# A two-layer encoder: the second layer's memory keys and values computed early, during the first layer, and kept in one buffer slot

### What is the reference?

```python
h = x
for l in range(2):
    h = h + hybrid_mixer(rms_norm(h, g_mix[l]), w_in[l], w_out[l], ...)
    h = h + memory_cross_attention(rms_norm(h, g_ca[l]), rms_norm(mem, g_mem[l]), wq[l], wkv[l], wo[l])
    h = h + hierarchical_moe(rms_norm(h, g_moe[l]), ...)      # 32 experts, top 2
return rms_norm(h, g_final)

def memory_cross_attention(xn, mn, wq, wkv, wo):
    q = xn @ wq                            # 4 heads of 256
    k, v = split(mn @ wkv, 2)              # wkv is 1024 x 2048
    p = softmax(q k^T / 16)
    return (p v) @ wo

def expert_block(xblk, eid):               # xblk: the tokens of this expert
    return (silu(xblk @ w1[eid]) * (xblk @ w3[eid])) @ w2[eid]
```

### Which lines change?

The memory is normalised once, in the first layer, and evicted twice, with each layer's gain; the second copy (`memT1`) lies over constants that the expert phase does not use, is also stored to memory, and the constants are loaded again at the boundary. The second layer's `wkv` comes in five parts. Three of 2 MB are put into the first layer's expert stream, ahead of expert matrices 0, 6 and 18; one of 1 MB is loaded at the boundary ahead of `w_in`, and the last, of 1 MB, late in the second layer's mixer. PE does the eight steps n of the work in the first layer's router (n=0), after the second hidden product of the first five pairs (n=1 to 5), around the norm at the boundary (n=6) and around the norm of the second layer's attention (n=7). The results stay in slot 3, so the first layer's expert stream goes round seven slots, and the second layer's mixer has three ring slots for its weights where it had four. The norm ahead of the attention starts on its first half as soon as that half of `h` is ready.

The diff, cut to its core:

```diff
+SLOTS_ALL = 8
+KEPT = 3
+PAIRS, QUADS = NE // 2, NE // 4
+OV_PAIR = 8
+KV_COLS = ((0, 512), (512, 512), (1024, 512), (1536, 256), (1792, 256))
+def freed_at(key):
+    kind, m = key
+    if kind == "kv":
+        return (2 * m, 2), ("kvx", 2 * m + 2)
+    i, c = m // 6, m % 6
+    if c < 2:
+        return (i, 0), ("x_w1", i + 1)
+    if c < 4:
+        return (i, 1), ("x_w3", i + 1)
+    return (i, c - 1), ("x_y", 2 * i + c - 3)
+def expert_stream(early, free_slots):
+    keys = [("x", m) for m in range(3 * NE)]
+    for place, j in reversed(early):
+        keys.insert(place, ("kv", j))
+    stands, stream = {}, []
+    for key in keys:
+        if len(stands) < len(free_slots):
+            s = free_slots[len(stands)]
+        else:
+            s = min(stands, key=lambda s: freed_at(stands[s])[0])
+        stream.append((key, s, stands.pop(s, None)))
+        stands[s] = key
+    return stream, sorted(stands, key=lambda s: freed_at(stands[s])[0]), stands
+STREAM0, _left, LAST0 = expert_stream(((0, 0), (6, 1), (18, 2)), (4, 5, 0, 6, 7, 1, 2))
+_a, _b, _c = [s for s in _left if s < 3]
+MIX_SLOT = ((0, 1, 2, 3, 0, 1, 2, 3, 0, 1, 2, 3, 4, 5, 0, 1, 2),
+            (_b, _c, _a, _b, _c, _a, _b, _c, _a, None, None, None, None, 4, 5, _c, _a))
+KV_SLOT = {3: _a, 4: _b}
+STREAM1, _, _ = expert_stream((), (_b, 4, 5, 6, 7, KEPT, _c, _a))
+STREAM = (STREAM0, STREAM1)
+SLOT = [{key: s for key, s, _ in st} for st in STREAM]
+HELD = [[key for key, _, _ in st].index(("x", 6 * OV_PAIR)) + len({s for _, s, _ in st}) - 3 for st in STREAM]
...
+    memT1 = K[:, LENT:].rearrange("p (a b) -> p a b", b=T)
+    memT1_kept = nc.dram_tensor("memT1_kept", [P, NK * T], F32, kind="Internal").ap()
...
     def turned_act(act, n, dstT, bank0, banks=4, chunks=(0, 1, 4, 5)):
         for k in chunks:
-            act.wait_ge(*past("turned", 4 * n + k // 2 + 1))
+            act.wait_ge(*past("turned", 4 * nth(n) + k // 2 + 1))
+            if n == 1:
+                act.activation(memT1[:, k, :], turned_chunk(k, bank0, banks), ACT.Copy, scale=gains[:, 4, k:k + 1])
             act.activation(dstT[:, k, :], turned_chunk(k, bank0, banks), ACT.Copy,
                            scale=gains[:, n, k:k + 1]).then_inc(S["turned_act"], 1)
...
+            for u, after in ((4, 2), (5, 4), (6, 6), (7, 8), (8, 11)):
+                sp.wait_ge(*past("proj", after))
+                w_in_load(sp, layer, u) if u < 7 else w_out_load(sp, layer, u)
+                if u == 7:
+                    sp.wait_ge(*past("mix_ready", 1))
+                    sp.dma_start(mem_sb, mem_v).then_inc(S["mem_in"], 16)
+            for u, after in ((9, 13), (10, 15)):
+                sp.wait_ge(*past("proj", after))
+                kv_load(sp, layer, MIX_SLOT[0][u], 512 * (u - 9), 512)
+        else:
+            sp.wait_ge(*past("kvx", 7, 0))
+            w_in_load(sp, layer, 2)
+            sp.dma_start(K[:, LENT:], a["const"][:, LENT:]).then_inc(consts_in, 16)
+            for u, after in ((3, 2), (4, 4), (5, 6), (6, 8), (7, 11), (8, 13)):
+                sp.wait_ge(*past("proj", after))
+                w_in_load(sp, layer, u) if u < 7 else w_out_load(sp, layer, u)
+            sp.wait_ge(*past("proj", 15))
+            kv_load(sp, 1, KV_SLOT[4], *KV_COLS[4])
+            sp.wait_ge(kept_out, 16)
+            sp.dma_start(slot(KV_SLOT[4])[:, UNIT // 2:], memT1_kept).then_inc(landed[KV_SLOT[4]], 16)
+        sp.wait_ge(*past("params", 16 * N_PARAMS[layer]))
         attention_loads(sp, layer)
...
     def mixer_pe(pe, layer):
+        if layer == 1:
+            kv_next_half(pe, 6, 0)
         norm_pe(pe, 0, xn, 0)
+        if layer == 1:
+            kv_next_half(pe, 6, 1)
         normed_T_ready(pe, 0)
...
+            sp.dma_start(memT1_kept, K[:, LENT:]).then_inc(kept_out, 16)
...
+        norm_squares(act, 2, h, prob.rearrange("p a b c -> p (a b c)").rearrange("p (a b) -> p a b", a=NT),
+                     lambda tt: past("mixed_added", 2 * tt + 2))
...
+        else:
+            kv_next_half(pe, 7, 0)
+            norm_pe(pe, 2, xn, 4)
+            kv_next_half(pe, 7, 1)
         normed_T_ready(pe, 2)
...
+            ready = (("kv", 8), ("q_proj", 2), ("q_proj", 4), ("att_o", 4), ("att_o", 4), ("att_out", 4), ("att_out", 4))
+        else:
+            ready = (("kvx", 8), ("q_proj", 2), ("q_proj", 4), ("att_o", 4), ("att_o", 4), ("att_o", 4), ("att_out", 4),
+                     ("att_out", 4))
+        for n, (name, count) in enumerate(ready):
+            sp.wait_ge(*past(name, count, 0 if name == "kvx" else layer))
+            stream_load(sp, layer, n)
+        experts_loads(sp, layer, len(ready), HELD[layer])
...
+    def stream_load(sp, layer, n):
+        (kind, m), s, before = STREAM[layer][n]
+        if before:
+            name, count = freed_at(before)[1]
+            sp.wait_ge(*past(name, count, layer))
+        if kind == "kv":
+            kv_load(sp, 1, s, *KV_COLS[m])
+        else:
+            i, c = m // 6, m % 6
+            matrix_load(sp, (w1_v, w3_v, w2_v)[c // 2], layer * NE + 2 * i + c % 2, s, landed[s])
...
-    def router_pe(pe):
+    def router_pe(pe, layer):
+        if layer == 0:
+            kv_next_keys(pe, 0, 0, range(NK))
+            kv_next_keys(pe, 0, 1, range(3))
         pe.wait_ge(*past("routed", 1))
         pe.matmul(ps[:, 6, 0:NE], C("before"), r_ea[:, 0, :], start=True, stop=True)
@@ -1572,9 +1706,11 @@
         pe.matmul(ps[:, 7, 0:NE], C("ones"), r_ea[:, 0, :], start=True, stop=False)
         pe.matmul(ps[:, 7, 0:NE], C("ones"), r_ea[:, 1, :], start=False, stop=True).then_inc(S["rank_mm"], 1)
+        if layer == 0:
+            kv_next_keys(pe, 0, 1, range(3, NK))
         pe.wait_ge(*past("sel", 2))
...
+        for u in (None, 0, 1):
+            s = KV_SLOT[3] if u is None else MIX_SLOT[1][u]
+            name, count = freed_at(LAST0[s])[1]
+            sp.wait_ge(*past(name, count))
+            if u is None:
+                kv_load(sp, 1, s, *KV_COLS[3])
+            else:
+                w_in_load(sp, 1, u)
...
+    KV_BANK = (2, 7, 7, 7, 7, 7, 5, 0)
+    def kv_next_w(pe, n):
+        part = n // 2 if n < 6 else n - 3
+        pe.wait_ge(*there((0, "mem" if part == 4 else "kv", part)))
+        s = SLOT[0][("kv", part)] if part < 3 else KV_SLOT[part]
+        cols = KV_COLS[part][1]
+        return slot(s)[:, 0:NK * cols].rearrange("p (k n) -> p k n", k=NK)
+    def kv_next_keys(pe, n, b, ks):
+        w, c0 = kv_next_w(pe, n), ((2 * n + b) % 4) * P
+        for k in ks:
+            ins = pe.matmul(ps[:, KV_BANK[n], b * T:(b + 1) * T], w[:, k, c0:c0 + P], memT1[:, k, :],
+                            start=(k == 0), stop=(k == NK - 1))
+        if b == 1 and k == NK - 1:
+            ins.then_inc(S["kvx"], 1)
+    def kv_next_values(pe, n):
+        w = kv_next_w(pe, n)
+        for k in range(NK):
+            ins = pe.matmul(ps[:, KV_BANK[n], :], memT1[:, k, (n % 2) * P:(n % 2 + 1) * P], w[:, k, :],
+                            start=(k == 0), stop=(k == NK - 1))
+        ins.then_inc(S["kvx"], 1)
+    def kv_next_half(pe, n, tt):
+        w = kv_next_w(pe, n)
+        m = memT1 if n == 6 else slot(KV_SLOT[4])[:, UNIT // 2:].rearrange("p (a b) -> p a b", b=T)
+        for k in range(NK):
+            ins = pe.matmul(ps[:, KV_BANK[n], tt * T:(tt + 1) * T], m[:, k, tt * P:(tt + 1) * P], w[:, k, :],
+                            start=(k == 0), stop=(k == NK - 1))
+        if tt == NT - 1:
+            ins.then_inc(S["kvx"], 1)
+    def kv_next_evac(act, n):
+        act.wait_ge(*past("kvx", n + 1, 0))
+        src = ps[:, KV_BANK[n], :]
+        if n < 4:
+            dst, src = kT1[:, 2 * n:2 * n + 2, :], src.rearrange("p (a b) -> p a b", a=2)
+        elif n < 6:
+            dst = vm1[:, n % 2, 0:512]
+        else:
+            dst, src = vm1[:, :, KV_COLS[n - 3][0] - D:KV_COLS[n - 3][0] - D + T], src.rearrange("p (a b) -> p a b", a=2)
+        act.activation(dst, src, ACT.Copy).then_inc(S["kvx_evac"], 1)
...
+            if layer == 0 and i < 5:
+                if i >= 2:
+                    pe.wait_ge(*past("x_added", 4 * (i // 2)))
+                if i > 0:
+                    pe.wait_ge(*past("kvx_evac", i + 1))
+                if i + 1 < 4:
+                    kv_next_keys(pe, i + 1, 0, range(NK))
+                    kv_next_keys(pe, i + 1, 1, range(NK))
+                else:
+                    kv_next_values(pe, i + 1)
+            if i == 0 and layer == 0:
+                pe.wait_ge(*past("kvx_evac", 1))
```

More of the change, by code:

```diff
@@ L62 @@
 N_CONST = _at
+LENT = CONST["rot"][0]
+assert N_CONST - LENT == NK * T
 ROWS = {}
@@ L81 @@
         (6, 0, 2, P), (6, 256, 1, P))
-PRE_SLOT = (0, 1, 2, 3, 0, 1, 2, 3, 0, 1, 2, 3, 4, 5, 0, 1, 2)
-EXPERT_SLOT = (3, 4, 5, 0, 6, 7, 1, 2)
-AROUND = len(EXPERT_SLOT)
+SLOTS_ALL = 8
[35 more added lines that the diff above has]
+HELD = [[key for key, _, _ in st].index(("x", 6 * OV_PAIR)) + len({s for _, s, _ in st}) - 3 for st in STREAM]
```

(130 more changed lines are left out.)

223 lines of the change are left out of this document (112 added, 111 removed).

### Where does the old version spend its time?

The page is one execution under the profiler, slowest core; times in us unless marked ns, Lnnn a source line. Parts: engine busy times, 40 slices in busy tenths (PEclk is TensorE's granted clock), DMA queues, the critical chain, the costliest instruction groups (busy, mean ns, idle before and its releaser), DMA issues. The chain is left out here.

```text
span 1574.0 us, 21202 instructions
## 1 busy us (share of the span) xinstructions
PE 1258.1 (80%) x9334; PEld 825.5 (52%) x9334; DVE 423.1 (27%) x936; ACT 275.8 (18%) x627; POOL 32.5 (2%) x42
## 2 busy tenths in 40 slices
PE   7999999987757667666599999998966766766665
PEld 6776658564434334334277766584633443443432
DVE  3574202252202202202144842022321022021022
ACT  3434101111101101101124241021110010010011
POOL 0210000000000000000003000000000000000000
PEclk9999999989878878979889999999998799798897
DMA  9415364359999999999952245535599999999995
GB/s 312 146 54 187 119 255 160 145 234 428 425 428 428 427 425 428 426 427 428 363 175 91 100 141 176 224 134 212 232 428 428 426 427 426 428 427 427 427 427 242
DMA packets 69851, 481.77 MB, mean 306 GB/s; under 512 B 12932, under 2 KB 17276, under 8 KB 45052
## 3 DMA queue, kind: packets, MB, share of 16 engines
q1 hardware_dynamic: 69756, 480.37, 75.0%
HBM read 479.30 MB, written 1.05 MB: 305 GB/s over the span
## 5 line engine op out<-in xcount | busy, mean ns | idle before, releaser
L1401 PE MATMUL ps<-ring,xnT 128*32 128x256 f32 x3072 | 252.3, 497 | 193.9 <-DMA ring<-in_moe_w 183.8
L1401 PEld LDWEIGHTS ps<-ring,xnT 128*32 128x32 f32 x3072 | 129.8, 138 | 318.2 <-issue 286.8
L928 PE MATMUL ps<-xnT,ring 128*128 128x256 f32 (+1 forms) x768 | 177.0, 390 | 2.0 <-ACT xnT L355 2.0
L928 PEld LDWEIGHTS ps<-xnT,ring 128*128 128x128 f32 (+1 forms) x768 | 144.9, 191 | 32.6 <-issue 6.0
L1690 DVE SCALAR_TENSOR_TENSOR arena<-arena,ps 128x256 f32<-128x256 f32 x32 | 13.5, 421 | 506.9 <-ACT arena L1629 506.9
L1420 PE MATMUL ps<-arena,xn 128*128 128x128 f32 x512 | 130.1, 411 | 4.0 <-DVE arena L1539 4.0
L1420 PEld LDWEIGHTS ps<-arena,xn 128*128 128x128 f32 x512 | 124.4, 334 | 16.4 <-issue 12.1
L1629 ACT ACTIVATE arena<-ps 128x256 f32<-128x256 f32 x32 | 12.3, 384 | 614.8 <-PE ps L1401 614.8
L1401 PE MATMUL ps<-arena,xnT 128*32 128x256 f32 x1024 | 74.7, 452 | 40.0 <-DMA arena<-in_moe_w 40.0
L1700 DVE COPY arena<-ps 32x256 f32<-32x256 f32 x128 | 54.3, 424 | 194.0 <-PE ps L1409 193.1
L1409 PE MATMUL ps<-ring,arena 128*32 128x256 f32 x1536 | 90.2, 386 | 13.3 <-ACT arena L1634 11.4
(11 more groups left out here) (263 smaller groups left out, 1092.6 us busy)
## 6 DMA issues: line engine op xcount, KB each, us to landing
ring<-in_moe_w SPq DMA_DIRECT2D x144, 2048.0 KB, 31.1
arena<-in_moe_w SPq DMA_DIRECT2D x48, 2048.0 KB, 31.2
ring<-in_w_in SPq DMA_DIRECT2D x10, 2048.0 KB, 9.5
ring<-in_ca_wkv SPq DMA_DIRECT2D x8, 2048.0 KB, 11.9
ring<-in_w_out SPq DMA_DIRECT2D x4, 2048.0 KB, 8.8
ring<-in_ca_wq SPq DMA_DIRECT2D x4, 2048.0 KB, 21.0
ring<-in_ca_wo SPq DMA_DIRECT2D x4, 2048.0 KB, 14.6
ring<-in_w_in SPq DMA_DIRECT2D x2, 1560.0 KB, 11.3
```

The lines of the kernel that those rows point to most:

```text
L928: ins = pe.matmul(ps[0:m, 4 + n % 2, b * T:(b + 1) * T], w[:, k, c0 + b * P:c0 + b * P + m], xnT[:, k, :], start=(k == 0), stop=(k == NK - 1))
L1401: ins = pe.matmul(out, lhs(e, k), half_of(s, k, fh), start=(k == 0), stop=(k == NK - 1))
```

### How long did it take before?

| What | Before |
|---|---|
| time, median of 3 runs (lowest to highest) | 1574.7 us (1573.67 to 1575.09) |
| profiled execution, time / span | 1575.76 / 1574.0 us |
| PE matmuls busy | 1258.1 us, 80% of the span |
| DMA queue of the weights | 480.37 MB, 75.0% of 16 engines |
| one expert matrix | 2048 KB, median 31.1 us from issue to landing |
| one unit of `wkv` | 2048 KB, median 11.9 us from issue to landing |

### What happened to the run time?

New time over old: 0.9848, so faster.

| | before | after |
|---|---|---|
| median (lowest to highest), 4 runs each | 1574.18 us (1572.96 to 1575.09) | 1549.74 us (1549.41 to 1551.75) |
| profiled execution, span | 1574.0 us | 1547.9 us |

The ratio of after to before is 0.9848, with a 95% interval of 0.9831 to 0.9865: 24.4 us faster, inside the stated range and 0.7 us from the stated time. The sum hit better than its terms did. The table cuts both profiled executions at the starts of the same instructions in the timeline (first expert product, last scatter product of an expert phase, first product of `w_in`, first product behind the mixer, first query product).

What follows compares the result with a forecast made beforehand. Transfers were taken to bound the expert phases, PE the second layer's mixer and attention. The terms -48.6 - 3 + 21 + 4 + 1 sum to -25.6 us, so about 1549 us, range 1542 to 1560.

Steps and rivals of the forecast that it cites:

- The attention: Second layer's attention: 55.6 us leave PE's path, about 7 stay, 48.6 us less; less work covers the norm, 1 us more.
- The early products: First layer's router and first five pairs: the six steps moved there fit into PE's idle time, costing nothing.
- The transfers: First layer's expert phase: four more units of 2.1 MB behind the stall, 19.7 us, taken as 21 for shorter rows.
- The boundary: Between the layers: w_in loads later and n=6 stands partly in PE's 3.86 us wait for the norm; 4 us more.
- The mixer: Second layer's mixer: loses the memory's transposes, 2.1 us, and about 1 us of waiting; 3 us less in the sum.
- The slower side: First five pairs: seven slots make transfers wait for PE, about 6 us lost in each, 1579 us; slower given 0.04.

### Why was the prediction right in its time and off in its terms?

**The main cause.** 48.4 us of TensorE's (PE's) products for keys and values left the second layer's attention, which runs at PE's pace, and the price was about 25 us of transfers in the first layer's expert phase, which runs at the pace of the transfers. The stretch from the first product behind the mixer to the first query product fell from 56.86 to 10.24 us. With 42 us of products of the same size put back into that stretch, and nothing else altered, the time rose from 1549.74 to 1589.32 us, above the 1574 us of before. The time of 1549.74 us against 1549 forecast is partly luck: the transfers cost 3.8 us more than forecast and the stretches ahead of it and the second expert phase, both set to 0, another 2.5, while the boundary cost 3.3 us less and the mixer gained 4.3 us more, of which some 1.7 us seem to belong to the profiled execution and not to the change (see the mixer below).

**The attention (48.6 us less, 1 us more for the norm): right.** 46.62 us were measured off the stretch from the first product behind the mixer to the first query product. PE was never idle there before (busy for 56.86 of 56.86 us), so each product taken out was worth its duration, less 1.1 us of waits that appeared around the norm (0.33 and 0.78 us). The window of the kernel before:

```profile
961.94:1018.80 56.86, 56.86 (x209) 38.24 (x208) 5.51 (x11) 7.50 (x14) 0.00 (x0) 1.00 0.72 258
```

It gives start and end, length, and first of the busy times that of PE. The second layer's remaining attention and router (96.06 to 95.90 us) and its expert phase (447.04 to 448.47 us, with 445.8 to 448.8 us in five variants of the same program) took nothing of note back.

**The early products fit into PE's idle time in the first layer: right in the pairs.** With three quarters of the products in the five pairs left out, 26 us of work, the first layer's expert phase was 470.35 us against 472.06. Ahead of them, with the first of the eight steps in its router, the change came 1.07 us later to the first expert product.

**The transfers (21 us more): the mechanism was right, the term too small; 24.83 us were measured.** Ahead of the phase every slot is full and the transfers stand still, so what counts is how many 2 MB units lie behind the stall: 88 before, 92 after, 4 x 4.91 us at 427 GB/s = 19.6 us. The forecast put 1.3 us on top for the shorter rows of `wkv`. With seven eighths of two of the early loads left out, the phase fell by 12.35 us; with the kept slot given back to the stream, by 8.45 us. A further 2.4 us of the growth is the restart: the first load behind the stall was now a part of `wkv`, and from 340 to 345 us the transfers ran at 244 GB/s, where they ran at 374 GB/s with the kept slot given back, and so an expert matrix first. The fourth unit, which takes an expert matrix's place ahead of the stall, is counted and was not tried by itself, and some 2.8 us of the 24.83 are left unexplained. The page "DMA: Bandwidth & Descriptors" of the Trainium skill puts the ceiling of the ports into the on-chip memory at 435 GB/s (section "Where 436 GB/s comes from"). The trace agrees with that as a ceiling: 426 to 428 GB/s over most of both expert phases, so more transfers there could not go faster, only take longer.

**The boundary (4 us more): wrong in size, 0.66 us were measured. The mixer (3 us less): wrong in size, 7.26 us less.** Both miss PE's granted clock. Before, PE was idle for 3.86 us ahead of the turning of the normed rows, and its clock fell to 0.50, the level of 1.2 GHz. The windows of the trace before show it:

```profile
785.00:790.00 5.00, 1.47 (x7) 1.47 (x8) 1.54 (x6) 2.76 (x5) 0.00 (x0) 0.78 1.06 384
790.00:795.00 5.00, 3.98 (x15) 3.31 (x14) 1.77 (x4) 1.43 (x4) 0.00 (x0) 0.50 1.05 387
795.00:800.00 5.00, 5.00 (x18) 4.09 (x17) 0.00 (x0) 0.00 (x0) 0.00 (x0) 0.70 1.15 292
```

Start and end of a window stand first, and the clock is the third column from the end. The turning took 3.68 us and the first 32 products of `w_in` 9.51 us. After, the step at the boundary fills most of the gap, and the windows of the trace after show the full clock of 2.4 GHz:

```profile
810.00:815.00 5.00, 4.59 (x23) 3.59 (x22) 2.27 (x7) 3.08 (x6) 0.00 (x0) 1.00 1.05 393
815.00:820.00 5.00, 5.00 (x32) 4.56 (x31) 1.70 (x4) 1.70 (x5) 0.00 (x0) 1.00 0.87 174
820.00:825.00 5.00, 5.00 (x25) 4.41 (x24) 0.00 (x0) 0.57 (x1) 0.00 (x0) 1.00 0.75 248
```

The same work took 2.05 and 7.07 us: 4.1 us back, 1.6 at the boundary and 2.4 in the mixer. A variant of the kernel before, in which only products further on in the second layer were left out, had 3.68 and 9.47 us again. The page "TensorE: Matmul & The Clock Gate" of the Trainium skill says in its Part 1 (section "What's actually happening") that "the default state is throttled, and activity releases the throttle". This agrees with 0.50 behind the idle time and 1.00 where products stand in it. With the boundary's step cut to a quarter, the clock stayed at full speed and the boundary was 2.3 us shorter; no run left the step out of the changed kernel altogether.

The rest of the boundary's miss is that PE waited for no load there: the step's second half took 2.3 us of path (3.30 us between the turning and the first product of `w_in`, where before a wait of 1.01 us stood), the faster turning gave 1.6 us back, and that is the 0.66 us. The rest of the mixer's gain is the memory's turning (2.1 us) and a wait of 1.1 us behind it, the two that were forecast, and 1.8 us more in the products of `w_in` (89.7 to 85.5 us in all). Most of these 1.8 us are luck: some 52 us into the mixer eight products of `w_in` took 0.55 to 0.64 us each before, where most take 0.38, and the granted clock was 0.60 from 845 to 849 us. In the profiled execution after it was 1.00 in the same place (869 to 873 us), but in all five variants of the changed kernel, which have the same mixer, such products came back, and the mixer took 163.1 to 163.2 us in four of them and 164.8 in the fifth. So the change seems to be worth about 5.6 us in the mixer rather than 7.26.

**The slower side (seven slots make the transfers wait for PE in the first five pairs, 1579 us): did not happen.** With an eighth slot the expert phase was 8.45 us shorter, and one unit fewer behind the stall with the faster restart make 7.3 us of that; at most 1.1 us are left for such waits. The 6 us lost in each pair did not follow from its figures either: 30.25 and 9.5 us of PE work are 39.75 of 40 us.

### What carries over to other kernels?

Work moved from a stage that one resource limits to a stage that another limits is priced twice, by each stage's own resource: products by their duration where PE is never idle, and next to nothing where it waits (26 us of them showed as 1.7 us here); loads by their bytes where the transfers are saturated. Count what lies ahead of a stall: a slot that is kept or lent costs one unit of transfer there, as much as a further load does. An idle gap of PE that is filled with useful products can also give back the slow clock behind the gap, here 4.1 us. A gain of 2 us in one stretch of one profiled execution may be that execution's own, as part of the mixer's was here.

### What did the hardware show that was not expected?

- After a stall the transfers came back more slowly behind a part of `wkv` (rows of 2 KB in memory) than behind an expert matrix (one contiguous 16 KB per partition): both were issued at 338.55 us, and from 335 to 345 us 1.25 MB were moved with the one first and 2.15 MB with the other. Over the first 6.45 us from the issue on it was 191 GB/s in the changed kernel and 206 GB/s in the variant with the early products cut, both with the `wkv` part first, against 330 GB/s with the kept slot given back and 325 GB/s in the kernel before, both with a matrix first. With seven eighths of the `wkv` part left out it was 333 GB/s. This is one event in each trace, and what in the part slows the restart was not tried.
- With 1.03 us of products in the gap at the boundary and 2.99 us of idle time between them and the turning, the granted clock stayed at 1.00; with no products there and 3.86 us of idle time it was 0.50 behind the gap. The first is one execution; in the second case the turning took 3.68 us in the kernel before and in a variant of it.
